# Rotary embedding without swapped projections: DMAs move the sine products between partitions

**Profiler page.** One profiled execution on the slowest core, in us unless ns is written; L12 is line 12 of the kernel. 1 busy time (PEld: TensorE's weight loads), 2 busy tenths in 40 slices (PEclk: granted clock), 3 DMA queues, 4 the chain that ended last, 5 costly groups with the idle time before them and its releaser, 6 DMA issues.

```text
span 1429.3 us, 23159 instructions; the slowest of 8 cores (1413.2 to 1429.3 us)
## 1 busy us (share of the span) xinstructions
PE 1343.1 (94%) x7376; PEld 648.5 (45%) x7376; DVE 746.2 (52%) x1362; ACT 786.7 (55%) x1333; POOL 82.6 (6%) x157
## 2 busy tenths in 40 slices
PE   3879999999999999998999999999999999999996
PEld 2324547444434446543433344654443334546455
DVE  6644556544664456626455345663645334656235
ACT  2447666324477675514357777651446767667235
POOL 1000000000000000000000000000000000000000
PEclk9989999999999999999999999999999999999998
DMA  8725868999773966999682386699977108676981
GB/s 152 120 52 95 149 117 175 189 184 188 133 159 76 161 118 125 201 178 179 127 166 69 58 165 116 127 213 186 171 147 146 52 30 139 128 132 108 171 150 60
DMA packets 44532, 193.37 MB, mean 135 GB/s; under 512 B 4992, under 2 KB 9344, under 8 KB 27136
## 3 DMA queue, kind: packets, MB, share of 16 engines
q0 software_dynamic: 23824, 153.10, 63.0%
q1 hardware_dynamic: 20160, 38.35, 8.6%
q10 hardware_dynamic: 432, 0.43, 0.1%
HBM read 329.49 MB, written 15.47 MB: 241 GB/s over the span
## 4 chain that ended last, share of the span: by engine, by line
PE 77%; DVE 7%; issue 6%; ACT 5%; DMA 3%; another core or an unknown queue 1%; DVEq 0%; ACTq 0%; POOL 0%; SPq 0%; POOLq 0%
PE psb L452 52%; PE psb L667 4%; PE psb L708 4%; PE psb L617 3%; PE psb L475 3%; PE psb L621 3%; DMA ws<-wstream 2%; ACT AR L1043 1%; DVE AR L1476 1%; PE psb L645 1%; PE psb L630 1%; PE psb L537 1%; PE psb L533 1%; DMA AR<-x 1%
## 5 line engine op out<-in xcount | busy, mean ns | idle before, releaser
L452 PE MATMUL psb<-AR,ws 128*128 128x512 bf16 (+1 forms) x2432 | 470.9, 347 | 15.8 <-DVE AR L1476 6.8
L452 PE MATMUL psb<-Rb,ws 128*128 128x512 bf16 x2096 | 474.3, 381 | 7.9 <-DMA ws<-wstream 5.0
L452 PEld LDWEIGHTS psb<-AR,ws 128*128 128x128 bf16 x2432 | 236.1, 98 | 232.2 <-issue 31.5
L452 PEld LDWEIGHTS psb<-Rb,ws 128*128 128x128 bf16 x2096 | 202.6, 98 | 254.3 <-issue 23.3
L1083 ACT ACTIVATE TMP<-psb 128x512 f32<-128x512 f32 x128 | 73.8, 603 | 201.6 <-PE psb L452 180.7
L1043 ACT ACTIVATE AR<-psb 128x1024 bf16<-128x1024 f32 (+1 forms) x144 | 139.3, 974 | 67.1 <-PE psb L621 65.5
L1516 POOL DMA_DIRECT2D ws<-wstream x151 | 80.4, 533 | 1290.2 <-PE psb L452 1165.7
L1476 DVE TENSOR_TENSOR AR<-TMP 128x512 bf16<-128x512 f32 x128 | 85.3, 687 | 69.0 <-ACT TMP L1083 68.9
L967 ACT ACTIVATE AR<-R 128x256 bf16<-128x256 f32 (+1 forms) x104 | 48.0, 462 | 118.8 <-DVE R L1301 70.0
L667 PE MATMUL psb<-AR,V 128*128 128x512 bf16 (+3 forms) x320 | 86.3, 358 | 20.7 <-DVE AR L1420 11.2
L617 PE MATMUL psb<-AR,KT 128*128 128x512 bf16 (+3 forms) x320 | 84.3, 354 | 4.5 <-DVE TMP L1409 4.4
(11 more groups left out here) (162 smaller groups left out, 1488.0 us busy)
## 6 DMA issues: line engine op xcount, KB each, us to landing
ws<-wstream POOLq DMA_DIRECT2D x135, 1024.0 KB, 12.4
ws<-wstream POOLq DMA_DIRECT2D x8, 768.0 KB, 10.1
AR<-x_features SPq DMA_DIRECT2D x12, 512.0 KB, 49.5
h_spill<-AR SPq DMA_DIRECT2D x24, 256.0 KB, 21.3
out<-TMP SPq DMA_DIRECT2D x24, 256.0 KB, 2.5
R<-h_spill SPq DMA_DIRECT2D x24, 256.0 KB, 3.6
ws<-wstream POOLq DMA_DIRECT2D x10, 512.0 KB, 8.9
xin<-x SPq DMA_DIRECT2D x6, 512.0 KB, 14.1
```

The source lines that it names most:

```text
L452: ins = e.matmul(T[key][0:m, 0:cols.stop - cols.start], wv[:, kc, col0:col0 + m], rhs[kc][:, cols], start=(kc == 0), stop=(kc == n - 1))
```

**Old kernel.**

- time, median of 3 (lowest to highest): 1430.62 us (1429.24 to 1432.64)
- profiled execution: time, span of its slowest core: 1431.25 us, 1429.3 us
- TensorE matmul, busy: 1343.1 us (94%), 7376 matmuls
- VectorE, busy: 746.2 us (52%)
- ScalarE, busy: 786.7 us (55%)
- chain that ended last: TensorE 77%, VectorE 7%, issue 6%, ScalarE 5%, DMA 3%
- weight queue (q0): 23824 packets, 153.10 MB, 63.0% of 16 DMA engines
- SyncE's queue (q1): 20160 packets, 38.35 MB, 8.6%
- a store of 256 KB (out<-TMP), issue to landing: 2.5 us median of 24

**Task.**

```python
def apply_rope(x, cos, sin):
    half = x.shape[-1] // 2
    xf = x.astype(jnp.float32)
    x1, x2 = xf[..., :half], xf[..., half:]
    return jnp.concatenate([x1 * cos - x2 * sin, x2 * cos + x1 * sin], axis=-1).astype(x.dtype)
...
    q = (rms_norm(q_lat, q_a_norm_g) @ w_q_b).reshape(bsz, seq, MLA_HEADS, MLA_QK)
    q_nope = q[..., :MLA_NOPE]
    q_rope = apply_rope(q[..., MLA_NOPE:], cos[:, :, None], sin[:, :, None])
    c_kv = rms_norm(kv_lat[..., :MLA_KV_RANK], kv_a_norm_g)
    k_rope = apply_rope(kv_lat[..., MLA_KV_RANK:], cos, sin)
    kv = (c_kv @ w_kv_b).reshape(bsz, seq, MLA_HEADS, MLA_NOPE + MLA_V)
```

**Patch.** The swapped projections and their weight columns are gone. VectorE makes both products of a rope tile from the one PSUM tile; SyncE then issues four DMAs that move the sine product's rows within SBUF by 32 partitions (32 rows to each), and VectorE adds what has landed to the cosine product. The query weights are two blocks, first the rope columns of all heads (WQR), then the others (WQN); key rope products come ahead of the query latent's normalisation. ScalarE takes over six copies of a group (two kt, two v, one qn and alr), and the wait of SyncE for the stored h moves behind the turns.

```diff
-    ('BA', 8, 512), ('BQ', 8, 512), ('KVK', 2, 1024), ('KVV', 2, 1024),
-    ('WQB0', 3, 1024), ('WQB1', 3, 1024),
+    ('BA', 8, 384), ('BQ', 8, 512), ('KVK', 2, 1024), ('KVV', 2, 1024),
+    ('WQR', 3, 512), ('WQN', 3, 1024),
...
+KT_BY_ACT, QN_BY_ACT = (0, 2, 3, 4, 6, 7), (0, 2, 3, 5, 6)
+V_BY_ACT = ((0, 0), (0, 1), (1, 1), (2, 0), (2, 1), (3, 1))
...
-                proj(('krs', g), wv, 128, rb)
                 proj(('alr', g), wq, 384, rb)
...
-                for hb in range(2):
-                    wv, s, n = weights(f'WQB{hb}', g)
+                for name, kind, count in (('WQR', 'qr', 4), ('WQN', 'qn', 8)):
+                    wv, s, n = weights(name, g)
                     pe.wait_ge(s, n)
-                    for hl in range(4):
-                        proj(('qn', g, hb * 4 + hl), wv, hl * 128, qn)
-                    for pl in range(2):
-                        proj(('qr', g, hb * 2 + pl), wv, 512 + pl * 128, qn)
-                        proj(('qs', g, hb * 2 + pl), wv, 768 + pl * 128, qn)
+                    for i in range(3):
+                        pe.wait_ge(*T.done('q', g, i))
+                    for i in range(count):
+                        proj((kind, g, i), wv, i * 128, qn)
...
+            def rope_products(g, k, key):
+
+                by_cos, by_sin, _ = rope_parts(k)
+                dve.wait_ge(*T.full(*key))
+                if k == 2:
+                    dve.wait_ge(*T.done('q', g, 2))
+                if k == 3:
+                    dve.wait_ge(half_turned[0], 64 * (g + 1))
+                    dve.wait_ge(k_rope, g + 1)
+                if k == 4:
+                    dve.wait_ge(half_turned[1], 64 * (g + 1))
+                    dve.wait_ge(q_rope, 4 * g + 1)
+                e.tensor_tensor(by_cos, T[key], T_c, ALU.mult).then_inc(half_cos, 1)
+                e.tensor_tensor(by_sin, T[key], T_s, ALU.mult).then_inc(T.empties(*key), 1)
+
+            def rope_sum(g, k, out, ready):
+
+                by_cos, _, turned = rope_parts(k)
+                dve.wait_ge(half_cos, 5 * g + k + 1)
+                dve.wait_ge(half_turned[k], 64 * (g + 1))
+                e.tensor_tensor(out, by_cos, turned, ALU.add).then_inc(ready, 1)
...
+                rope_products(g, 0, ('kr', g))
+                dve.wait_ge(rstd_ready, 2 * g + 2)
+                for i in range(3):
+                    dve.wait_ge(*T.full('q', g, i))
+                    e.scalar_tensor_tensor(AR[:, 2 + i, :], T[('q', g, i)], pvc(PV_QG + i), TMP[:, 0, :], ALU.mult, ALU.mult).then_inc(T.empties('q', g, i), 1)
...
+                rope_products(g, 1, ('qr', g, 0))
+                rope_sum(g, 0, KR[:, t0:t0 + TG], k_rope)
+                rope_products(g, 2, ('qr', g, 1))
+                rope_products(g, 3, ('qr', g, 2))
+                rope_sum(g, 1, AR[:, QR[0], :], q_rope)
+                rope_products(g, 4, ('qr', g, 3))
+                rope_sum(g, 2, AR[:, QR[1], :], q_rope)
+                for h in (1, 4):
+                    copy_out(AR[:, 5 + h, :], ('qn', g, h))
+                rope_sum(g, 3, AR[:, QR[2], :], q_rope)
+                copy_out(AR[:, 12, :], ('qn', g, 7))
+                rope_sum(g, 4, AR[:, QR[3], :], q_rope)
...
+            def turn_halves(g):
+
+                for k, key in enumerate((('kr', g), ('qr', g, 0), ('qr', g, 1), ('qr', g, 2), ('qr', g, 3))):
+                    _, by_sin, turned = rope_parts(k)
+                    sp.wait_ge(*T.done(*key))
+                    for q in range(4):
+                        to = 32 * (q + 1 - 2 * (q % 2))
+                        e.dma_start(out=turned[to:to + 32, :], in_=by_sin[32 * q:32 * q + 32, :]).then_inc(half_turned[k], 16)
```

More of the change, by code:

```diff
@@ L91 @@
 NPV = 80
-C_AT = 256
+C_AT = 128
 ALPHA = 2.0 ** 0.25
@@ L164, in block_end @@
         return ('gq', g, int(name[3]) * 2 + 1)
-    if name[:3] == 'WQB':
-        return ('qs', g, int(name[3]) * 2 + 1)
     if name[:3] == 'BGV':
@@ L177, in block_end @@
         return ('f2', g, hf, (int(name[4]) % 4) * 2 + 1, len(parts(g, 2)) - 1 if hf else 0)
-    return {'BA': ('krs', g), 'BQ': ('alr', g), 'KVK': ('kt', g, 7), 'KVV': ('v', g, 3, 1)}[name]
+    return {'BA': ('kr', g), 'BQ': ('alr', g), 'KVK': ('kt', g, 7), 'KVV': ('v', g, 3, 1), 'WQR': ('qr', g, 3), 'WQN': ('qn', g, 7)}[name]
 def gate_order(gate, y, ahead):
@@ L203, in plan_psum @@
         T.tile(('qstat', g), 7)
-        T.ring(('krs', g), 'F', F)
         T.ring(('alr', g), 'F', F)
@@ L210, in plan_psum @@
                 T.ring(('v', g, tt, half), 'F', F)
-        for hb in range(2):
-            for hl in range(4):
-                T.ring(('qn', g, hb * 4 + hl), 'F', F)
-            for pl in range(2):
-                T.ring(('qr', g, hb * 2 + pl), 'F', F)
-                T.ring(('qs', g, hb * 2 + pl), 'F', F)
+        for p in range(4):
+            T.ring(('qr', g, p), 'F', F)
+        for h in range(8):
+            T.ring(('qn', g, h), 'F', F)
         ntile = 4 * g + 3
@@ L353, in build_program @@
         k_rope = sem("k_rope_ready")
+        half_cos, half_sin = sem("rope_cos_product_ready"), sem("rope_sin_product_ready")
+        half_turned = [sem(f"rope_sin_product_turned{i}") for i in range(5)]
         lat_sq = sem("latent_squares_ready")
@@ L430, in p_done, with rope_parts @@
             return p_used, sum(4 * i for i in range(g)) + p * g + i // 4 + 1
+        def rope_parts(k):
+            return [(TMP[:, 4, :], TMP[:, 5, :], TMP[:, 6, :]),
+                    (XIN[:, 0, :], XIN[:, 1, :], XIN[:, 2, :]),
+                    (XIN[:, 3, :], TMP[:, 7, :], TMP[:, 0, :]),
+                    (TMP[:, 1, :], TMP[:, 5, :], TMP[:, 6, :]),
+                    (TMP[:, 4, :], XIN[:, 1, :], XIN[:, 2, :])][k]
         def masked_count(g, p, kt):
@@ L590, in pe_program @@
                         ins.then_inc(T.fills(*key), 1)
-                for i in range(3):
-                    pe.wait_ge(*T.done('q', g, i))
                 qn = [AR[:, 2 + i, :] for i in range(3)]
-                for hb in range(2):
-                    wv, s, n = weights(f'WQB{hb}', g)
+                for name, kind, count in (('WQR', 'qr', 4), ('WQN', 'qn', 8)):
+                    wv, s, n = weights(name, g)
                     pe.wait_ge(s, n)
-                    for hl in range(4):
-                        proj(('qn', g, hb * 4 + hl), wv, hl * 128, qn)
-                    for pl in range(2):
-                        proj(('qr', g, hb * 2 + pl), wv, 512 + pl * 128, qn)
-                        proj(('qs', g, hb * 2 + pl), wv, 768 + pl * 128, qn)
+                    for i in range(3):
+                        pe.wait_ge(*T.done('q', g, i))
+                    for i in range(count):
+                        proj((kind, g, i), wv, i * 128, qn)
                 order = key_order(g)
@@ L851, in log_sum_of @@
                 act.wait_ge(*T.full('rec', g, h))
-                act.wait_ge(*((o_ready, 4 * g + h // 2) if h >= 2 else T.done('q', g, 2)))
+                act.wait_ge(*((o_ready, 4 * g + h // 2) if h >= 2 else (q_rope, 4 * g + 4)))
                 e.activation(TMP[:, h % 2, :], T[('rec', g, h)], AF.Ln).then_inc(T.empties('rec', g, h), 1)
@@ L1024, in act_program @@
                     rope_sines(0, TMP[:, 3, :], TMP[:, 2, :])
-                for h in range(0, 8, 2):
+                act.wait_ge(*T.full('alr', g))
+                e.activation(A4[:, :], T[('alr', g)], AF.Identity, bias=pvc(PV_ONE), scale=1.0).then_inc(T.empties('alr', g), 1)
+                for h in KT_BY_ACT:
                     copy_out(KT[:, h, g * TG:(g + 1) * TG], ('kt', g, h))
@@ L1028, in act_program @@
                     act.wait_ge(x_var, 4 * NG)
-                for tt in range(4):
-                    copy_out(V[:, g * 4 + tt, 0:512], ('v', g, tt, 0))
-                for h in range(0, 8, 2):
+                for tt, half in V_BY_ACT:
+                    copy_out(V[:, g * 4 + tt, half * 512:(half + 1) * 512], ('v', g, tt, half))
+                for h in QN_BY_ACT:
                     copy_out(AR[:, 5 + h, :], ('qn', g, h))
@@ L1320, in rope_sign @@
                 dve.wait_ge(sin_raw, 1)
-                for q in (0, 2):
+                for q in (1, 3):
                     n = dve.step(e.tensor_scalar(TMP[32 * q:32 * q + 32, 3, :], TMP[32 * q:32 * q + 32, 3, :], -1.0, None, ALU.mult))
@@ L1369, in dve_program @@
                     e.scalar_tensor_tensor(AR[:, i, :], T[('c', g, i)], pvc(PV_KVG + i), TMP[:, 1, :], ALU.mult, ALU.mult).then_inc(T.empties('c', g, i), 1)
-                dve.wait_ge(rstd_ready, 2 * g + 2)
-                for i in range(3):
-                    dve.wait_ge(*T.full('q', g, i))
-                    e.scalar_tensor_tensor(AR[:, 2 + i, :], T[('q', g, i)], pvc(PV_QG + i), TMP[:, 0, :], ALU.mult, ALU.mult).then_inc(T.empties('q', g, i), 1)
                 if g:
@@ L1395, in dve_program @@
+                for i in range(3):
+                    dve.wait_ge(*T.full('q', g, i))
```

(24 more changed lines are left out.)

**Effect.** Run time went up by 3.7%.

The changed kernel took 1481.74 us, median of 9 runs, against 1431.45 us for the kernel before, timed beside it: 1.0367 times as long, 95% interval 1.034 to 1.0395. The forecast had the direction, but its range ended at 1474 us.

What follows compares the result with a forecast made beforehand. TensorE was taken as the limit: fewer matmuls alone would give 1422 us. Against that, waits for the turns lose about 30 us in four groups, taken as about 24 us; predicted 1455 us, range 1421 to 1474 us.

Steps and rivals of the forecast that it cites:

- the sign: Whole kernel: slower after the change, chance 0.67, against 0.27 faster and 0.06 within 0.2%.
- the wait: Rope stage: each of five sums per group waits for four DMAs moving 256 KB while weights fill the DMA engines.
- the alternation: DMA engines in the rope stage: if weight and turn packets alternate, eight per engine take about 6 us.
- the price of the rest: Kernel without the new wait: some 2 to 3 us saved per group, next to nothing in the first, giving 1422 us.
- the 17.5 us of matmuls taken away: TensorE: 20 swapped key and query rope matmuls fewer per group, 4.4 us each group, 17.5 us in four.
- the size of a turn: DMA engines beside the weight stream: eight packets per engine take about 6 us; four query tiles queue behind one another.
- That row: Profile row cited in the prediction: a 256 KB store issued in this stretch landed after 11.3 us.
- where the wait bites: VectorE: copies of heads 1 and 4 behind the second query sum, head 7's behind the third; first V product 8 us late.
- the discount: Loss over four groups: about 30 us cut to about 24 us, as weight slots may fill and the stream thin out.

**Why the prediction was wrong.**

**The main cause.** The rope's sine products now cross partitions by DMA, and in this stage the weight stream fills the DMA engines, so the first query turn of each group took 12.4 to 15.3 us from its product to its sum. VectorE stood 41.7 us for these four turns and TensorE 46.8 us for the PSUM bank behind them. That this is nearly the 49.1 us by which the profiled span grew is in part chance: against the same kernel without the turns the span grew by 56.4 us, 45.0 of them in which TensorE stood idle and 11.4 in which it took longer for the same matmuls, and 7.3 us had been gained by the rest of the change. With three weight blocks held back until the sums were made, and nothing else changed, a turning DMA landed after 2.0 us instead of 9.7 in the median and the kernel took 1432.69 us instead of 1481.74; with the turns left out it took 1420.75 us.

**Right: the sign, the wait, the alternation, and the price of the rest.** The forecast named the turns behind the weight stream as the new wait and let the packets of the two queues alternate; in the last group's stall, between 1111 and 1118 us, the engines served 183 packets of the weights and 182 of the turns. It put the kernel without that wait at 1422 us; left without the turns it took 1420.75 us. Of the 17.5 us of matmuls taken away, about 9 us showed there (0.9937 of 1428.7 us is 9.0 us less), as forecast; what took the other 8.5 us was argued from VectorE's work, and no run shows it.

**Wrong: the size of a turn.** It was worked out as eight weight packets of 0.65 us and eight short ones of 0.09 us per engine, about 6 us, with landing some 7 us after the product. In the changed kernel it was 12.4 to 15.3 us. Two terms failed. Each DMA brings 16 small packets beside its 32 rows, so twelve packets per engine and turn go by, not eight. With 0.56 us to a weight packet (0.915 x 16 x 7 / 183) and 0.07 us to the other, twelve pairs take 12 x 0.63 = 7.6 us; this is an estimate from the seven microseconds from 1111 us. And the wait before the first packet was left out: it came 3.8 us after the first DMA had been issued in the last group (3.8 to 4.7 us in the others), and until then the engines served weight packets alone. With the weight blocks held back it came after 1.0 us. Together that is 11.4 us, and the sum began 12.3 us after the issue. What holds the first packet up stays open; that the weight stream does is shown. The trace of the kernel before had shown it already: two stores of 256 KB, issued at 1082.75 and 1084.80 us beside the weight stream, landed after 11.3 us in the median, and from 1083 to 1086 us no packet of their queue was served. That row was the measurement, and the arithmetic beside it should have given way.

**Wrong: where the wait bites.** The forecast let four turns queue at 6 us each and hold up the copies behind the second and third sum. The turns did queue, and in the last group the second took 15.1 us from its product to its sum; but it was the first sum that did the damage. The fourth rope tile's products stand behind the first sum on VectorE, so its PSUM bank stays taken, and TensorE stood before the sixth query head (10.3 us in the last group, 13.6 us at the most). Meanwhile no weight slot came free: in the last group no weight block was issued between 1107.52 and 1126.44 us, and the stream ran dry near 1121 us. In the two microseconds from 1122 us SyncE's queue was then served 303 packets, after 182 in the seven from 1111 us, and the second turn cost only 2.3 to 2.7 us more, the third and fourth none.

**Wrong: the discount.** About 30 us were worked out and 24 forecast, because the stream might thin out. It did thin out, but only once the first turn had already cost its twelve microseconds and TensorE had stood. In the last group its granted clock was 0.63 in ten microseconds without a matmul and 0.69 in the next ten; the six matmuls after the stall took 2.72 us, 0.45 us each, where 48 of them took 10.52 us, 0.22 us each, at a granted clock of 1.00 in the kernel before. That is the level of 1.2 GHz against 2.4, and no term of the sum had it; over the whole run TensorE was busy 11.4 us longer with the turns than without them, for the same 7296 matmuls. The Trainium skill, "TensorE: Matmul & The Clock Gate", section "Part 1: The HAM clock gate", describes a TensorE that falls to half its clock after standing idle; this trace agrees with 0.45 against 0.22 us.

The Trainium skill, "DMA: Bandwidth & Descriptors", section "Queues, rings and completion order", says that each DMA engine goes round the queues it has work for packet by packet, and finishes a packet before it turns to the next queue. This trace agrees, counting packets as the profile does: 183 of one queue and 182 of the other once both were being served. So does the run with half the bytes to a row, where the first turns took 14.5 to 15.2 us, no less than the 12.4 to 15.3 us with whole rows.

**What to carry to other kernels.**

Before a step on the critical path is moved to a DMA, look at the share of the DMA engines in that stretch and at what a small transfer there took to land, not at the median over the whole run: here 64 KB took 2.0 us in the median with the weight stream held back and 9.7 us with it running, and half the bytes did not make it land sooner. Count every packet of the transfer, the small ones too, and the wait before the first. Where such a transfer is needed, hold back prefetches that the stretch does not use; that alone gave back 49 us (1481.74 to 1432.69), though it brought the kernel only level with the one before. And put nothing behind the wait, on an engine that works in order, that frees a buffer another engine wants soon; this follows from the trace, and no run with another order was made.

**What was not expected of the hardware.**

A DMA that joins a full weight stream did not get its share at once: 3.8 to 4.7 us passed before the first packet of the first query turn was served, and the weights had the engines to themselves; from then on the two queues alternated one for one. SyncE's queue used only 7.6% of the DMA engines' time in the 13 us of the stall, and still its DMAs landed after 8.8 us (the four of the first turn) and 11.5 us (the eight behind them) in the median: a queue's small share of the time says nothing of the time its transfers take. With the stream held back most landed in 2.0 us (1.9 at the least, 6.8 at the most), though each turn is issued close behind the one before.
